# Two-layer diffusion backbone: order of y-row and rotation-table loads, and position of the layer-1 conditioning in the sweep

### Which function is being tuned?

```python
D_MODEL, BATCH, SEQ, CTX_LEN, CHUNK, WINDOW = 1024, 8, 4096, 256, 128, 128

def adaln(cond, w, b):
    m = jax.nn.silu(cond) @ w + b
    return jnp.split(m, 3, axis=-1)

def mixer_ab(h, w_in, v_g, s_w, s_b, w_out):
    z = h @ w_in
    u, v, g_a, x_b, g_b = jnp.split(z, [A_W, 2 * A_W, 3 * A_W, 3 * A_W + B_W], axis=-1)
    v = layer_norm(v, v_g).reshape(bsz, L // CHUNK, CHUNK, A_HEADS, A_HEAD_DIM)
    sv = jnp.einsum('bnphc,hqp->bnqhc', v, s_w) + s_b.T[:, :, None]
    y_a = u * sv.reshape(bsz, L, A_W) * jax.nn.silu(g_a)
    f = jnp.real(jnp.fft.fft2(xb, axes=(1, 3), norm='ortho'))
    y_b = f * jax.nn.silu(g_b)
    return jnp.concatenate([y_a, y_b], axis=-1) @ w_out

# layer 0, latent tokens and context
shift, scale, gate = adaln(c[:, None, :], ada_w[0], ada_b[0])
shift_c, scale_c, gate_c = adaln(c_ctx, ada_w[0], ada_b[0])
h = rms_norm(x, norm_g[0]) * (1.0 + scale) + shift
hc = rms_norm(ctx, norm_g[0]) * (1.0 + scale_c) + shift_c
ctx = ctx + gate_c * mixer_ab(hc, ...)
x = x + gate * mixer_ab(h, ...)
# layer 1: window attention over context keys and +-128 latent keys
shift, scale, gate = adaln(c[:, None, :], ada_w[1], ada_b[1])
h = rms_norm(x, norm_g[1]) * (1.0 + scale) + shift
q, k, v, g = split_c(h @ w_in)
q, k = rope_2d(q, row, col), rope_2d(k, row, col)
o = window_attention(q, k, v, k_c, v_c, sink_logit[0])
x = x + gate * ((o * jax.nn.silu(g)) @ w_out_c[0])
return rms_norm(x, final_g)
```

### Which lines change?

In the sweep, a new step "scd" at the end of the context part does the spreading of layer 1's silu columns, which stood in front of the first layer-1 conditioning block. The context part now spans main steps 40 to 113 (73 steps, before 40 to 130), the layer-1 conditioning steps 122 to 197 (75 steps, before 141 to 199, 58 steps), and the part behind it steps 197 to 200. Ahead of the loop, the x rows of tiles 2 and 3 are asked for behind the first group of y rows instead of ahead of it. In the loop, the y rows are asked for ahead of the rotation tables instead of behind them.

```diff
--- before.py
+++ after.py
@@ -337,7 +337,7 @@
         part1 += ctx[24:]
         for j in range(2):
             part1 += [("co", (j, 0)), ("co", (j, 1)), ("cfin", j)]
-        part1 += [("adal", (1, ADA1[0])), ("adal", (1, ADA1[1]))]
+        part1 += [("scd", 1), ("adal", (1, ADA1[0])), ("adal", (1, ADA1[1]))]
         part2 = []
         for i, cb in enumerate(ADA1):
             part2 += [("ada", (1, cb))] + ([("adal", (1, ADA1[i + 2]))] if i < 10 else [])
@@ -360,7 +360,7 @@
                 main += [("mix", (m, h - 1))] if h else []
             main.append(("mix", (m, 3)))
         out, at = [("norm", t) for t in range(4)] + [("turn", (0, h)) for h in range(4)], 0
-        for part, lo, hi in ((gates, 25, 31), (part1, 40, 130), (part2, 141, 199), (part3, 199, 202), (part4, 232, 246)):
+        for part, lo, hi in ((gates, 25, 31), (part1, 40, 113), (part2, 122, 197), (part3, 197, 200), (part4, 232, 246)):
             out += main[at:lo]
             for i in range(lo, hi):
                 out.append(main[i])
@@ -1098,11 +1098,12 @@
                     ada(0, cb, modg[:, (cb - 8) * 256:(cb - 7) * 256])
                 else:
                     if cb == ADA1[0]:
-                        e.wait_ge(*P.filled(("co", 1, 1)))
-                        scd_of(1)
                         e.wait_ge(*C.at("wsx", 7))
                         e.wait_ge(*C.at("woutc", 7))
                     ada(1, cb, mod1[:, cb * 256:(cb + 1) * 256])
+            elif w == "scd":
+                e.wait_ge(*P.filled(("co", 1, 1)))
+                scd_of(1)
             elif w == "modT":
                 modT_of(1)
             elif w == "dturn":
@@ -1524,11 +1525,11 @@
         e.dma_start(out=d_yT.ap()[:, 7, 0:512], in_=syb[0][:, 0:512]).then_inc(*C.landed("sye", 0, 0))
         e.dma_start(out=esink[:], in_=bass.AP(d_sink, 0, [[0, 128], [1, 16]])).then_inc(*C.landed("consl", 1, 1))
         e.dma_start(out=maskf[:], in_=d_mask.ap()).then_inc(*C.landed("consl", 2, 2))
-        x1_load(2)
-        x1_load(3)
         e.wait_ge(*C.at("syl", 2))
         e.wait_ge(*C.at("sye", 0))
         e.dma_start(out=yTg[1][:], in_=d_yT.ap()[:, :, 256:512]).then_inc(*C.landed("yl", 2, 1))
+        x1_load(2)
+        x1_load(3)
         e.dma_start(out=d_yT.ap()[:, 7, 512:S], in_=syb[0][:, 512:S]).then_inc(*C.landed("syl", 3, 0))
         x1_load(4)
         x1_load(5)
@@ -1543,15 +1544,15 @@
                 if k >= 6:
                     e.wait_ge(*C.at("sto", k - 6))
                     x1_load(k)
-                if k >= 3:
-                    for w_ in ("q0", "q1", "kv"):
-                        e.wait_ge(*P.emptied((w_, k - 3)))
-                    rope_load(k)
                 if k % 2 == 0 and k > 2:
                     if k >= 4:
                         for cb in range(2):
                             e.wait_ge(*P.filled(("op", k - 3, cb)))
                     e.dma_start(out=yTg[k // 2 % 2][:], in_=d_yT.ap()[:, :, k * 128:(k + 2) * 128]).then_inc(*C.landed("yl", k, k // 2 % 2))
+                if k >= 3:
+                    for w_ in ("q0", "q1", "kv"):
+                        e.wait_ge(*P.emptied((w_, k - 3)))
+                    rope_load(k)
             elif w == "store":
                 e.wait_ge(*C.at("fin", k))
                 e.dma_start(out=d_out.ap()[k * 128:(k + 1) * 128, :], in_=x1t[k % 6][:]).then_inc(*C.landed("sto", k, k % 6))
```

### What did one profiled run look like?

How to read it: one execution, slowest core, us unless ns; L and a number is a source line. 1 busy time by engine, 2 the same in 40 slices (tenths; PEclk the granted TensorE clock), 3 DMA queues, 4 the chain that set the end, 5 groups by cost and what they waited for, 6 DMA issues and landing times.

```text
span 1253.5 us, 29669 instructions; the slowest of 8 cores (1242.7 to 1253.5 us)
## 1 busy us (share of the span) xinstructions
PE 1163.8 (93%) x9560; PEld 588.2 (47%) x9560; DVE 768.1 (61%) x1445; ACT 621.2 (50%) x828; POOL 425.8 (34%) x512
## 2 busy tenths in 40 slices
PE   2697989998999988879999999999999999999997
PEld 0443445543345457335454455454544454545553
DVE  0324465644444446547877777777777777778775
ACT  1013232331321136137667666676666666766785
POOL 0213255631454210124333334334343333332432
PEclk9998999998998999889999999999999999999999
DMA  8987443427774967300211112122121121112101
GB/s 275 200 196 212 154 133 95 136 83 233 233 253 99 186 164 259 140 22 4 89 54 66 61 54 90 37 70 73 37 90 54 42 84 54 60 67 71 37 19 68
DMA packets 61650, 136.51 MB, mean 109 GB/s; under 512 B 6080, under 2 KB 40384, under 8 KB 55744
## 3 DMA queue, kind: packets, MB, share of 16 engines
q1 hardware_dynamic: 50272, 114.67, 28.4%
q0 software_dynamic: 2016, 11.57, 5.6%
q10 hardware_dynamic: 9216, 8.39, 2.0%
HBM read 112.62 MB, written 33.55 MB: 117 GB/s over the span
## 4 chain that ended last, share of the span: by engine, by line
PE 80%; DMA 7%; issue 4%; DVE 3%; POOL 2%; SPq 2%; ACT 1%; ACTq 0%; POOLq 0%; DVEq 0%
PE p L769 22%; PE p L539 10%; PE p L756 9%; PE p L827 9%; PE p L793 7%; PE p L813 6%; PE p L531 5%; PE p L739 4%; DMA s_awstl<-ada_w 2%; DMA s_adab<-ada_b 2%; DMA xb_scratch<-s_xbo 2%; PE p L552 1%; PE p L506 1%; PE p L515 1%; DMA sgb_scratch<-s_sgo 1%
## 5 line engine op out<-in xcount | busy, mean ns | idle before, releaser
L964 ACT ACTIVATE s_PT<-p 128x1024 bf16<-128x1024 f32 x316 | 309.7, 1023 | 77.4 <-PE p L793 77.2
L769 PE MATMUL p<-s_winc,s_hTl 128*128 128x512 bf16 x1280 | 298.4, 380 | 0.0
L769 PEld LDWEIGHTS p<-s_winc,s_hTl 128*128 128x128 bf16 x1280 | 119.8, 98 | 143.8 <-issue 16.6
L539 PE MATMUL p<-s_hT,s_win 128*128 128x512 bf16 x768 | 179.4, 382 | 1.3 <-ACT s_sga L836 0.7
L531 PE MATMUL p<-s_win,s_hT 128*128 128x512 bf16 x512 | 126.8, 401 | 7.2 <-DVE s_hT L1012 4.7
L1413 POOL TENSOR_TENSOR s_og<-s_on,s_sgl 128x512 bf16<-128x512 f32 x64 | 102.7, 1605 | 65.3 <-DVE s_on L1273 48.7
L756 PE MATMUL p<-s_wout,s_yTg 128*128 128x512 bf16 x480 | 115.3, 384 | 6.3 <-DMA s_yTg<-yT_scratch 6.3
L827 PE MATMUL p<-s_wo,s_ogT 128*128 128x512 bf16 x512 | 120.6, 380 | 0.3 <-DVE s_sgl L1238 0.3
L1252 DVE TENSOR_TENSOR s_PT<-s_PT,s_maskb 128x1024 bf16<-128x1024 bf16 x124 | 115.1, 928 | 3.6 <-ACT s_PT L964 3.5
L1402 POOL TENSOR_TENSOR s_qr<-s_ra,s_rb 128x512 bf16<-128x512 f32 x64 | 87.9, 1373 | 84.5 <-DVE s_rb L1231 84.5
L539 PEld LDWEIGHTS p<-s_hT,s_win 128*128 128x128 bf16 x768 | 73.7, 98 | 90.6 <-issue 10.6
(11 more groups left out here) (167 smaller groups left out, 1729.2 us busy)
## 6 DMA issues: line engine op xcount, KB each, us to landing
s_xt<-x SPq DMA_DIRECT2D x32, 512.0 KB, 11.5
s_x1t<-x SPq DMA_DIRECT2D x32, 512.0 KB, 3.6
out<-s_x1t SPq DMA_DIRECT2D x32, 512.0 KB, 2.7
s_awst<-ada_w SPq DMA_DIRECT2D x12, 1024.0 KB, 13.4
s_awstl<-ada_w SPq DMA_DIRECT2D x12, 1024.0 KB, 6.7
s_yTg<-yT_scratch SPq DMA_DIRECT2D x15, 512.0 KB, 4.8
s_win<-w_in_ab POOLq DMA_DIRECT2D x5, 1024.0 KB, 18.5
s_winc<-w_in_c POOLq DMA_DIRECT2D x5, 1024.0 KB, 24.2
```

The lines of the kernel that those rows point to most:

```text
L539: i = e.matmul(out=P.f[z][:, 0:nt], lhsT=win[:, blk, k, c * 128:(c + 1) * 128], rhs=h[:, k, :], start=k == 0, stop=k == 7)
L769: i = e.matmul(out=P.f[z][:], lhsT=hT1[k % 2][:, kk, :], rhs=winc[:, blk, kk, :], start=kk == 0, stop=kk == 7)
L964: e.activation(out=PT[i % NP][:], in_=ap(P.f[z], 0, [[1, 1024]]), func=AF.Exp, scale=0.125).then_inc(P.free[z], 1)
```

### How fast was the old version?

| | before |
|---|---|
| median of 3 runs | 1258.03 us (1255.91 to 1258.9) |
| the profiled execution | 1255.86 us |
| its span, slowest core | 1253.5 us (cores 1242.7 to 1253.5) |
| PE busy | 1163.8 us, 93% |
| DVE, ACT, POOL busy | 768.1, 621.2, 425.8 us |
| share of the chain that ended last | PE 80%, DMA 7%, issue 4%, DVE 3% |
| loads of layer-1 conditioning weights | 12 of 1024 KB, median 6.7 us from issue to landing |
| loads of y rows | 15 of 512 KB, median 4.8 us |

### Did it help?

Faster: a run takes 0.7% less time than it did.

The changed kernel took 1249.77 and 1248.14 us in its two undisturbed runs; the ratio to the kernel before is 0.993, 95% interval 0.9906 to 0.9955, so about 8.8 us less than 1258.03 us.

What follows compares the result with a forecast made beforehand. The prediction took TensorE to bound the kernel, idling only at a few named waits. Gains of 27 us against costs of 16 us gave minus 11 us, so 1247 us, range 1236 to 1256; faster 0.83, same 0.10, slower 0.07.

Steps and rivals of the forecast that it cites:

- this part: Loop: y rows of tile 4 asked for earlier, so their 6.3 us wait and its slow clock go; 8 to 9 us gained.
- 18 us of gains against 16 us of new costs: Sweep: gains of 6 us (spread columns) and 12 us (later conditioning waits), against new waits, slow clock and denser context work.
- Spreading the silu columns early: Sweep, before the first layer-1 conditioning block: spread columns come thirteen steps ahead of first use; 6 us gained.
- The waits of the later conditioning blocks: Sweep, sixth group of tokens: about 7 steps between blocks instead of 6 removes waits of 3.1, 0.4, 3.6 us; 12 us with clock.
- A new wait for the weights of the fourth conditioning block: Sweep, start of fifth group: weights' asking held back until a normalized tile is free; 8 to 9 us wait, 3 us clock.
- The third block: Sweep, third layer-1 conditioning block, near the start of the fifth group: a new wait of 2 us.
- Packing the context into 73 steps: Sweep, context part: work packed into 73 steps instead of 90 costs 3 us.
- the last conditioning block's wait: Sweep: 3.6 us, counted among the sixth group's waits that should go as later blocks get more steps between them.
- each old wait as gained with its slow clock: Sweep and loop: a TensorE wait and the slower clock behind it go one for one into the end; 2.5 us clock each.

### Why was the prediction right in its sum and off in some of its terms?

**The main cause of the outcome.** The kernel got 8.8 us faster (ratio 0.993) because one load of y rows no longer stands behind a wait that has nothing to do with it. With only the exchange of the two askings in the loop, the kernel took 0.9931 (0.99 to 0.9962) of the time before, and on all eight cores the loop became 714 us long instead of 722 to 724 us. The y rows of tile 4 had been asked for at 546.42 us, behind the rotation tables, whose asking waited for VectorE to empty the q1 and k/v banks of tile 1; TensorE idled 6.3 us and then did eight matmuls in 3.57 us instead of 1.90. Asked for first, the rows went out at 535.70 us and TensorE found them. The prediction gave this part 8 to 9 us, for the wait and the clock together, and with the exchange alone it measured 8.7 us. The Trainium skill says in "DMA: Bandwidth & Descriptors", section "Anatomy of one DMA — SWDGE (gpsimd) path", that DMA engines do not wait on semaphores and that any such wait happens on the issuing sequencer before dispatch; the trace agrees: the two askings stand 0.47 us apart at 545.95 and 546.42 us, both behind VectorE's product that ended at 545.8 us.

**The sweep was forecast as nearly even, and was.** The prediction set 18 us of gains against 16 us of new costs there. With the sweep's part alone the kernel took 0.9992 (0.9977 to 1.0008) of the time before. Its terms were less exact than their sum, and that their errors cancelled was luck:

- *Spreading the silu columns early, 6 us forecast.* As the only change it brought 3.8 us (0.997, 0.9953 to 0.9988). The mechanism was right: the 4.0 us wait is gone and the clock of its stretch is 1.00. The size was too high by the clock term, at least by the middle of the interval.
- *The waits of the later conditioning blocks, 12 us forecast with their clock.* The waits themselves did go: they had been 3.3 to 7.2 us a core, and in the changed kernel every core has one wait of 5.0 to 7.7 us, at the fourth block, with 0.3 us besides it on two cores. But at the last conditioning block the wait came back as another one, and its clock was not gained; that is told below under what the prediction left out.
- *A new wait for the weights of the fourth conditioning block, 8 to 9 us forecast, and 3 us of clock.* It came for the forecast reason and was 5.0 to 7.7 us: the asking stood behind x rows whose buffer VectorE freed at 280.4 us. With only this one load asked for ahead of them, the kernel took 0.9879 (0.985 to 0.9909) of the time before, 6.4 us less than the changed one (good to about 5 us), and the wait fell to 0.9 to 3.5 us a core.
- *The third block, 2 us forecast.* It cost at most 0.3 us a core.
- *Packing the context into 73 steps, 3 us forecast.* It cost nothing: with the early spreading and the packing the kernel took 0.9955 (0.9932 to 0.9979), no more than with the early spreading alone, and the waits on core 0 from 60 to 265 us summed to 16.1 us, against 18.0 us before.
- *What the prediction left out.* It counted the last conditioning block's wait (3.6 us in its rows) to the sixth group of tokens and to the blocks that get more room. That block stands at the start of the seventh group, 3 main steps behind the block before it in the old kernel and 4 in the new one, and the turning of the modulation rows follows 2 main steps later in both. Before, TensorE waited 2.4 to 3.6 us for the block's weights. With that delay VectorE had time to end a normalization of 2.8 us, which stands ahead of its sum of the block, and the sum, before TensorE came to the turning. Now the weights are there in time, TensorE comes to the turning earlier, and it waits 2.5 us for VectorE, on all eight cores: the sum starts at 377.68 us, behind the normalization, while the block's matmuls ended at 374.1 us. The 32 matmuls of the turning take 5.8 to 7.0 us instead of 3.7 to 4.6 us. The stretch from 372 to 390 us has a mean clock of 0.72, where it was 0.81. This cost was read from the traces and not isolated by a run of its own.

The step that failed in the argument was thus the one that took each old wait as gained with its slow clock once its cause was gone. At the last block some 3 us of waiting for weights turned into 2.5 us of waiting for VectorE, and the clock near it was low for 10 us on every core, where it had been low for 7 us in the median of the cores. Nor had all of the old slow clock stood behind the weights' wait: of the 0.81 over 18 us in the slowest core's trace before, half was behind that wait (granted clock 0.50 from 379 to 381 us) and half behind the turning (0.50 from 386 to 388 us). The packing and the third block, forecast as 5 us of costs and measured as next to nothing, made up for it in the sum. How the costs of moving the conditioning divide between the fourth block and the turning stays partly open: net of the waits that went, moving it cost about 5 us by the ratios (0.9955 to 0.9992) and about 6 us by the stage lengths, each good to about 4 us.

### What carries over to other kernels?

In a DMA queue that an engine feeds in program order, a load is late by the longest wait of any asking ahead of it, so order the askings by when their buffers come free, not by tile. When work is spread evenly over main steps, look at where the steps cost TensorE no time and where the queue stands in waits: a distance of four steps was enough in one part of a group, and 7 us short at its seam. When you take a wait away, look at what other engines did during it: here the weights' wait had given VectorE time for a normalization, and once it was gone TensorE waited 2.5 us for VectorE, with a low clock behind it as before.

### What did the runs show of the hardware that was not expected?

Where TensorE waited only 2.5 us and then had the turning's two-column matmuls to do, its clock was low, and the first 7 us of that work did not bring it back. The timeline of the changed kernel, core 6, and the busy times of two stretches of it (length, busy time of PE, PEld, DVE, ACT and POOL, granted clock, DMA share, GB/s):

```profile
373.06 1.07 PE L506 MATMUL p<-s_awstl,s_scd 128*32 128x256 f32 x16
...
374.06 1.90 PE L531 MATMUL p<-s_win,s_hT 128*128 128x512 bf16 x8
...
375.00 2.76 DVE L1003 TENSOR_SCALAR s_xn<-s_xt,s_ss 128x1024 bf16<-128x1024 f32 x1 [4.43 <-POOL s_ss L1296]
...
377.68 0.41 DVE L988 TENSOR_TENSOR s_mod<-p,s_adab 128x256 f32<-128x256 f32 x1
...
378.45 6.96 PE L515 MATMUL p<-s_sel,s_mod 128*128 128x2 f32 x32 [2.49 <-DVE s_mod L988]
...
385.65 3.10 PE L531 MATMUL p<-s_win,s_hT 128*128 128x512 bf16 x7 [0.24 <-issue]
```

```profile
370.00:378.00 8.00, 5.96 (x39) 2.32 (x37) 3.57 (x4) 4.67 (x8) 5.83 (x7) 1.00 0.47 147
379.00:388.00 9.00, 8.76 (x37) 7.28 (x38) 2.96 (x6) 0.00 (x0) 3.46 (x4) 0.50 0.00 0
```

Before the wait eight matmuls took 1.90 us. Behind it the 32 two-column matmuls kept TensorE occupied for 6.96 us, and the projection after them was still slow: 3.10 us for seven. The two DVE lines are the normalization and the sum of the last block that TensorE waited for. In the kernel before, core 2, the same 32 took 3.72 us:

```profile
375.85 2.76 DVE L1003 TENSOR_SCALAR s_xn<-s_xt,s_ss 128x1024 bf16<-128x1024 f32 x1 [0.51 <-POOL s_ss L1295]
...
377.41 1.07 PE L506 MATMUL p<-s_awstl,s_scd 128*32 128x256 f32 x16 [3.58 <-DMA s_awstl<-ada_w]
...
378.42 3.54 PE L531 MATMUL p<-s_win,s_hT 128*128 128x512 bf16 x8
...
378.61 0.42 DVE L988 TENSOR_TENSOR s_mod<-p,s_adab 128x256 f32<-128x256 f32 x1
...
381.75 3.72 PE L515 MATMUL p<-s_sel,s_mod 128*128 128x2 f32 x32
...
385.33 3.56 PE L531 MATMUL p<-s_win,s_hT 128*128 128x512 bf16 x8
```

```profile
382.00:385.00 3.00, 3.00 (x29) 3.00 (x29) 0.00 (x0) 1.74 (x3) 1.25 (x4) 1.00 0.12 44
386.00:388.00 2.00, 2.00 (x6) 0.76 (x5) 1.00 (x5) 0.00 (x0) 0.00 (x0) 0.50 0.00 0
```

Here the projection ahead of the turning is slow (3.54 us for eight), the turning itself fast, at clock 1.00, and the projection behind it slow again (3.56 us), at clock 0.50. No wait stands between the turning and this second slow stretch. So it was on seven of the eight cores before: the clock fell 2.4 to 3.6 us after the turning's first matmul, and no wait of TensorE stood between the block's matmuls and that point. Only on core 0 it stayed high, and the projection behind ran fast, 1.67 us for seven; there the block's wait had been 2.42 us and the 32 took 3.70 us. In the changed kernel the clock fell between 0.2 us ahead of the turning's first matmul and 1.2 us behind it, on all eight cores. So a long row of two-column matmuls is a poor bridge between wide ones in this kernel: on 15 of the 16 cores the wide ones behind it began at the low clock. The clock thus falls there without a wait too; with the wait of 2.5 us it fell earlier and stayed low longer. What decides how long it stays low these traces leave open. The Trainium skill, "TensorE: Matmul & The Clock Gate", section "What's actually happening", has two states of the clock, 1.2 and 2.4 GHz, set by how busy TensorE was of late; the granted clocks of 0.50 and 1.00 above and the factor of nearly two between 3.56 and 1.90 us for the same eight matmuls agree.
